# One core, two transformer blocks: the last expert's output added by a one-hot product, the final root on ScalarE, the experts' fetches and stores written out

**Trace summary.** The page is one execution under the profiler, slowest core; times in us unless marked ns, Lnnn a source line. Parts: engine busy times, 40 slices in busy tenths (PEclk is TensorE's granted clock), DMA queues, the critical chain, the costliest instruction groups (busy, mean ns, idle before and its releaser), DMA issues.

```text
span 2634.6 us, 36850 instructions
## 1 busy us (share of the span) xinstructions
PE 2442.1 (93%) x13805; PEld 1903.0 (72%) x13805; DVE 1325.5 (50%) x1990; ACT 904.9 (34%) x1700; POOL 1057.9 (40%) x1005
## 2 busy tenths in 40 slices
PE   6999899999999888899999799979989999899995
PEld 5777688888586556688888788869978897545442
DVE  3334255335364775435434665651277542667674
ACT  3344322223211674322223333331255301255452
POOL 7554444444015004444444644526732375411112
PEclk8999999999999999899999899989999899899998
DMA  4111333333242000333331211112211122399997
GB/s 131 57 49 56 90 95 96 96 95 101 67 116 69 1 1 17 97 96 103 96 96 33 76 43 47 41 48 80 80 33 33 30 90 66 136 307 349 356 357 246
DMA packets 267868, 268.50 MB, mean 102 GB/s; under 512 B 13339, under 2 KB 198518, under 8 KB 267750
## 3 DMA queue, kind: packets, MB, share of 16 engines
q1 hardware_dynamic: 262998, 253.91, 30.2%
q0 software_dynamic: 4752, 12.98, 2.0%
HBM read 256.10 MB, written 10.75 MB: 101 GB/s over the span
## 4 chain that ended last, share of the span: by engine, by line
PE 78%; DVE 8%; ACT 6%; DMA 4%; issue 3%; POOL 1%; SPq 0%; DVEq 0%; POOLq 0%; ACTq 0%
PE psum L2714 16%; PE psum L2718 16%; PE psum L2717 16%; PE psum L2280 3%; PE psum L1493 3%; PE psum L2357 2%; DMA ring_tile<-in_w_up 2%; PE psum L2423 2%; PE psum L833 2%; PE psum L835 2%; PE psum L834 2%; PE psum L2238 1%; PE psum L2243 1%; PE psum L2244 1%; PE psum L2366 1%
## 5 line engine op out<-in xcount | busy, mean ns | idle before, releaser
L2714 PE MATMUL psum<-x_hi,w_hi 128*128 128x264 f32 (+1 forms) x1536 | 525.7, 342 | 31.1 <-DVE x_lo L754 20.9
L2717 PE MATMUL psum<-x_lo,w_hi 128*128 128x264 f32 (+1 forms) x1536 | 516.0, 336 | 0.0
L2789 POOL TENSOR_TENSOR w_lo<-ring_tile,w_hi 128x1024 fp32r<-128x1024 f32 x128 | 307.2, 2401 | 384.3 <-ACT w_hi L2772 382.3
L792 POOL TENSOR_TENSOR w_hi<-ring_tile,one 128x256 fp32r<-128x256 f32 (+1 forms) x284 | 233.2, 847 | 485.5 <-PE psum L2718 450.9
L2714 PEld LDWEIGHTS psum<-x_hi,w_hi 128*128 128x128 f32 x1536 | 292.7, 191 | 68.0 <-issue 33.4
L2718 PE MATMUL psum<-x_hi,ring_tile_lo 128*128 128x264 f32 (+1 forms) x1088 | 340.3, 313 | 0.0
L2717 PEld LDWEIGHTS psum<-x_lo,w_hi 128*128 128x128 f32 x1536 | 293.1, 191 | 29.4 <-issue 1.2
L796 POOL TENSOR_TENSOR ring_tile_lo<-ring_tile,w_hi 128x256 fp32r<-128x256 f32 (+1 forms) x284 | 296.7, 1071 | 8.2
L3005 DVE TENSOR_TENSOR h<-psum,h 128x512 f32<-128x512 f32 x80 | 55.0, 691 | 337.4 <-PE psum L2718 270.1
L2772 ACT ACTIVATE w_hi<-ring_tile 128x1024 fp32r<-128x1024 f32 x128 | 135.0, 1057 | 251.7 <-PE psum L2718 240.9
L2718 PEld LDWEIGHTS psum<-x_hi,ring_tile_lo 128*128 128x128 f32 x1088 | 207.1, 190 | 11.8
(11 more groups left out here) (424 smaller groups left out, 4985.7 us busy)
## 6 DMA issues: line engine op xcount, KB each, us to landing
ring_tile<-in_mlp_w SPq DMA_DIRECT2D x128, 512.0 KB, 3.9
ring_tile<-in_w_gate SPq DMA_DIRECT2D x64, 512.0 KB, 7.2
ring_tile<-in_w_up SPq DMA_DIRECT2D x64, 512.0 KB, 6.9
ring_tile<-in_w_down SPq DMA_DIRECT2D x64, 512.0 KB, 7.6
ring_tile<-in_w_in SPq DMA_DIRECT2D x52, 512.0 KB, 3.8
ring_tile<-in_sb_w_qkv SPq DMA_DIRECT2D x24, 512.0 KB, 3.8
ring_tile<-in_nsa_w_kv SPq DMA_DIRECT2D x12, 512.0 KB, 3.6
ring_tile<-in_sb_w_o SPq DMA_DIRECT2D x8, 512.0 KB, 3.5
```

The source lines that it names most:

```text
L792: last = pool.tensor_tensor(hi[:, cols], raw[:, cols], one[:, :].broadcast_to([P, D // len(parts)]), ALU.mult)
L2714: upper = pe.matmul(dst, a_hi, b_hi, start=first, stop=False)
L2717: pe.matmul(dst, a_hi, b_lo, start=False, stop=False)
L2789: pool.tensor_tensor(lo, raw, hi.bitcast(F32), ALU.subtract).then_inc(split_w, 1)
```

**Starting point.**

| | before |
|---|---|
| median of three runs | 2636.33 us (2635.84 to 2636.38) |
| profiled execution's own time | 2636.44 us |
| span of the profile | 2634.6 us |
| mean granted PE clock, share of full | 0.968 |
| PE busy | 2442.1 us (93%) |
| DVE busy | 1325.5 us (50%) |
| ACT busy | 904.9 us (34%) |
| POOL busy | 1057.9 us (40%) |

**Task.**

```python
def expert_choice_ffn(u, w_router, w_gate, w_up, w_down):
    b, L, d = u.shape
    cap = CAPACITY_FACTOR * L // N_EXPERTS
    logits = jnp.einsum('bld,de->ble', u, w_router).astype(jnp.float32)
    aff = jax.nn.softmax(logits, axis=-1)
    top_aff, top_idx = lax.top_k(jnp.swapaxes(aff, 1, 2), cap)
    xs = jax.vmap(lambda ub, ib: ub[ib])(u, top_idx)
    hid = jax.nn.silu(jnp.einsum('becd,edf->becf', xs, w_gate)) * jnp.einsum('becd,edf->becf', xs, w_up)
    y = jnp.einsum('becf,efd->becd', hid, w_down) * top_aff[..., None].astype(u.dtype)
    return jax.vmap(lambda yb, ib: jnp.zeros((L, d), yb.dtype).at[ib.reshape(-1)].add(yb.reshape(-1, d)))(y, top_idx)
...
        h = h + expert_choice_ffn(rms_norm_2(h, g_ffn[layer]), ...)
    return rms_norm_2(h, g_final)[:, N_META:]
```

**Modification.** There are four parts.

1. PE multiplies the one-hot matrix of expert 15 by the identity, right after routing; ACT keeps the result in `last_rows` (66 x 512). Expert 15 has no store. After its outputs are in `ys`, eight products of `last_rows` and `ys` spread them over the four tiles in PSUM, and DVE adds each tile to `h`, which SP reads back once the store of expert 14 has landed.
2. The final root is taken by ACT as exp(-0.5 ln(x + eps)) right behind the square; the add and the scaling of the four tiles alternate on DVE.
3. POOL's fetches and stores of the experts are written out, with indices read straight from `pick_no`: the copies of the indices and the drains are gone. Fetches run five experts ahead of the stores in POOL's order, not four.
4. On ACT and DVE the split of expert 1's gate weights moves ahead of the tokens of expert 1 and expert 0's sigmoid and product. The later order stays as it was.

```diff
+AHEAD = 5
...
-            sp.wait_ge(ex_out, EXPERTS * 16)
+            sp.wait_ge(ex_out, (EXPERTS - 1) * 16)
             for t in range(QT):
                 sp.dma_start(h[:, t, :], y_dram[t * P:(t + 1) * P, :]).then_inc(tile_in[t], 16)
...
+            for t in range(QT):
+                last = pe.matmul(bank[5][0:CAP, t * P:(t + 1) * P], one_hot[:, (EXPERTS - 1) % 4, t, :], ident_bf[:, :], start=True, stop=True)
+            last.then_inc(fin_sq, 1)
             idle_turns_pe(pe, 2)
+
+        def last_rows_act(act):
+            act.wait_ge(fin_sq, 1)
+            act.activation(last_rows[:, :], bank[5][0:CAP, :], ACT.Copy).then_inc(fin_sq, 1)
+
+        def last_add_pe(pe):
+            pe.wait_ge(fin_sq, 2)
+            pe.wait_ge(ex_ye, EXPERTS + 1)
+            for t in range(QT):
+                for n in range(2):
+                    last = pe.matmul(bank[2 * t + n][:, :], last_rows[:, t * P:(t + 1) * P], ys[:, 1, 512 * n:512 * n + 512], start=True, stop=True)
+                last.then_inc(fin_ms, 1)
+
+        def final_act(act):
+            for t in range(QT):
+                act.wait_ge(h_upd, H_FFN + t + 1)
+                act_t.inc(act.activation(u_rows[:, t, :], h[:, t, :], ACT.Square, scale=D ** -0.5, accum_out=ssq[:, 0, t:t + 1]))
+                act.wait_ge(act_step, act_t.value())
+                act_t.inc(act.activation(rstd[:, t:t + 1], ssq[:, 0, t:t + 1], ACT.Ln, bias=eps_col[:, :]))
+                act.wait_ge(act_step, act_t.value())
+                act.activation(rstd[:, t:t + 1], rstd[:, t:t + 1], ACT.Exp, scale=-0.5).then_inc(fin_sd, 1)
+
+        def final_dve(dve):
+
+            def added(t):
+                dve.wait_ge(tile_in[t], 32)
+                dve.wait_ge(fin_ms, t + 1)
+                dve.tensor_tensor(h[:, t, :], psum[:, 2 * t:2 * t + 2, :].rearrange("p c n -> p (c n)"), h[:, t, :], ALU.add).then_inc(h_upd, 1)
+
+            def scaled(t):
+                dve.wait_ge(fin_sd, t + 1)
+                dve.scalar_tensor_tensor(h[:, t, :], h[:, t, :], rstd[:, t:t + 1], gain_bc[:, :], ALU.mult, ALU.mult).then_inc(fin_h, 1)
+
+            added(0)
+            added(1)
+            dve.wait_ge(gain_in, 48)
+            for t in range(QT):
+                scaled(t)
+                if t + 2 < QT:
+                    added(t + 2)
...
-        def ex_put(pool, i, u):
-            e = i * 2 + u
+        def ex_stored(pool, e):
+            pool.wait_ge(ex_out, e * 16)
+            pool.sem_inc(ex_done, 1)
+
+        def ex_put(pool, e):
+            if e:
+                ex_stored(pool, e)
             pool.wait_ge(ex_ye, e + 2)
-            pool.tensor_copy(no_put[:, u, :], pick_no[:, bass.ds(e, 1)])
-            pool.drain()
-            pool.indirect_dma_start(y_dram[:, :], bass.IndirectOffsetOnAxis(ap=no_put[:, u, :], axis=0), ys[:, u, :], None,
+            pool.indirect_dma_start(y_dram[:, :], bass.IndirectOffsetOnAxis(ap=pick_no[:, e:e + 1], axis=0), ys[:, e % 2, :], None,
                                     compute_op=ALU.add).then_inc(ex_out, 16)
...
             token_rows_act(act, QT)
             ex_split_act(act, "ex_first", 0, 0, 0, 0, 0)
             ex_split_act(act, "ex_first", 0, 0, 0, 0, 1)
+            last_rows_act(act)
             ex_tokens_act(act, 0, 0)
+            ex_split_act(act, "ex_loop", 0, 0, 0, 1, 0)
             ex_tokens_act(act, 0, 1)
             ex_act(act, 0, 0)
             with loop(act, EXPERTS // 2 - 1) as turn:
-                for m in range(2):
-                    ex_split_act(act, "ex_loop", 0, turn, turn, 1, m)
+                ex_split_act(act, "ex_loop", 0, turn, turn, 1, 1)
...
                 ex_act(act, turn + 1, 0)
-            for m in range(2):
-                ex_split_act(act, "ex_last", 0, 0, EXPERTS // 2 - 1, 1, m)
+                ex_split_act(act, "ex_loop", 0, turn + 1, turn + 1, 1, 0)
+            ex_split_act(act, "ex_last", 0, 0, EXPERTS // 2 - 1, 1, 1)
             ex_act(act, EXPERTS // 2 - 1, 1)
-            for t in range(QT):
-                act.wait_ge(tile_in[t], 32)
-                act.activation(u_rows[:, t, :], h[:, t, :], ACT.Square, scale=D ** -0.5, accum_out=ssq[:, 0, t:t + 1]).then_inc(fin_sq, 1)
+            act.preload_act_table_set(LN_EXP)
+            final_act(act)
...
+            ex_split_dve(dve, "ex_loop", 0, 0, 0, 1, 0)
             ex_tokens_dve(dve, 0, 1)
             ex_hid_dve(dve, 0, 0)
-            ex_split_dve(dve, "ex_loop", 0, 0, 0, 1, 0)
...
-            for e in range(4):
-                if e == EARLY:
-                    pool.wait_ge(ex_no, 2)
-                ex_get_first(pool, e)
-            ex_put(pool, 0, 0)
-            with loop(pool, EXPERTS // 2 - 2) as turn:
-                ex_get(pool, turn + 2, 0)
-                ex_put_next(pool, turn, 1)
-                ex_get(pool, turn + 2, 1)
-                ex_put_next(pool, turn + 1, 0)
-            for e in range(EXPERTS - 3, EXPERTS):
-                ex_put_next(pool, e // 2, e % 2)
-            for t in range(QT):
-                mean_sq, root = ssq[:, 0, t:t + 1], rstd[:, t:t + 1]
-                pool.wait_ge(fin_sq, t + 1)
-                pool.tensor_scalar(root, mean_sq, EPS2, None, ALU.add).then_inc(fin_ms, 1)
-                pool.wait_ge(fin_ms, t + 1)
-                pool.tensor_tensor(root, root, neg_half[:, :], ALU.pow).then_inc(fin_sd, 1)
+            for e in range(AHEAD):
+                ex_get(pool, e)
+            for e in range(EXPERTS - 1):
+                ex_put(pool, e)
+                if e + AHEAD < EXPERTS:
+                    ex_get(pool, e + AHEAD)
```

More of the change, by code:

```diff
@@ L350, in build_program @@
         pick_no = at("pick_no", [CAP, EXPERTS], XN_AT + 3040, U32)
-        no_get = at("no_get", [CAP, 2, 1], XN_AT + 3104, U32)
-        no_put = at("no_put", [CAP, 2, 1], XN_AT + 3136, U32)
         aff_now = at("aff_now", [CAP, 2, 1], XN_AT + 3168)
@@ L362, in build_program @@
         xs_lo = at("xs_lo", [P, 2, KT, CAP], STAGE_AT + 4224, F32R)
+        last_rows = at("last_rows", [CAP, SEQ], STAGE_AT + 49664)
         act_sig = at("act_sig", [CAP, EXPERT_FF], STAGE_AT + 8448)
@@ L2324, in ex_out_dve, with ex_get @@
             last.then_inc(ex_ye, 1)
-        def ex_put(pool, i, u):
-            e = i * 2 + u
+        def ex_stored(pool, e):
[4 more added lines that the diff above has]
+                ex_stored(pool, e)
             pool.wait_ge(ex_ye, e + 2)
-            pool.tensor_copy(no_put[:, u, :], pick_no[:, bass.ds(e, 1)])
-            pool.drain()
-            pool.indirect_dma_start(y_dram[:, :], bass.IndirectOffsetOnAxis(ap=no_put[:, u, :], axis=0), ys[:, u, :], None,
+            pool.indirect_dma_start(y_dram[:, :], bass.IndirectOffsetOnAxis(ap=pick_no[:, e:e + 1], axis=0), ys[:, e % 2, :], None,
                                     compute_op=ALU.add).then_inc(ex_out, 16)
[L2334 to L2340, removed]
+        def ex_get(pool, e):
+            if e in (0, EARLY):
+                pool.wait_ge(ex_no, 1 + e // EARLY)
             pool.wait_ge(ex_xt, e + 1)
@@ L2343, in ex_get_first @@
                                     bass.IndirectOffsetOnAxis(ap=pick_no[:, e:e + 1], axis=0)).then_inc(ex_x[e % 2], 16)
[L2345 to L2350, removed]
         def mm_T(pe, dst, slot, src, k0=0, k1=KT, begun=None):
@@ L2884, in _ @@
             ex_down_pe(pe, "ex_last", 12, 0, last, 1, False)
+            last_add_pe(pe)
         def ff_act(act, m, upd):
@@ L3107, in _ @@
             ex_out_dve(dve, EXPERTS // 2 - 1, 1)
-            dve.wait_ge(gain_in, 48)
-            for t in range(QT):
-                dve.wait_ge(fin_sd, t + 1)
-                dve.scalar_tensor_tensor(h[:, t, :], h[:, t, :], rstd[:, t:t + 1], gain_bc[:, :], ALU.mult, ALU.mult).then_inc(fin_h, 1)
+            final_dve(dve)
         @block.gpsimd
@@ L3149, in _ @@
                 token_pool(pool, t)
-            pool.wait_ge(ex_no, 1)
             pool.wait_ge(h_out, 32)
             pool.wait_ge(u_out, 16 * T2)
-            for e in range(4):
-                if e == EARLY:
-                    pool.wait_ge(ex_no, 2)
-                ex_get_first(pool, e)
-            ex_put(pool, 0, 0)
-            with loop(pool, EXPERTS // 2 - 2) as turn:
-                ex_get(pool, turn + 2, 0)
-                ex_put_next(pool, turn, 1)
-                ex_get(pool, turn + 2, 1)
-                ex_put_next(pool, turn + 1, 0)
-            for e in range(EXPERTS - 3, EXPERTS):
-                ex_put_next(pool, e // 2, e % 2)
-            for t in range(QT):
-                mean_sq, root = ssq[:, 0, t:t + 1], rstd[:, t:t + 1]
-                pool.wait_ge(fin_sq, t + 1)
-                pool.tensor_scalar(root, mean_sq, EPS2, None, ALU.add).then_inc(fin_ms, 1)
-                pool.wait_ge(fin_ms, t + 1)
-                pool.tensor_tensor(root, root, neg_half[:, :], ALU.pow).then_inc(fin_sd, 1)
+            for e in range(AHEAD):
[4 more added lines that the diff above has]
```

(1 more changed line is left out.)

**Effect.** Run time stayed within half a per cent, down by 0.13%.

| | before | after |
|---|---|---|
| three runs ahead of the change, median | 2636.33 us | |
| 20 runs each, side by side, median | 2633.14 us (2631.16 to 2636.6) | 2629.59 us (2625.98 to 2635.11) |
| ratio after / before, 95% interval | | 0.9987 (0.9981 to 0.9993) |
| profiled execution's own time | 2636.44 us | 2628.29 us |
| span of the profile | 2634.6 us | 2626.5 us |

The kernel became faster by 0.13%, 3.5 us by the medians. The two profiled executions are 8.15 us apart. That is more than twice the measured change: only one of the 20 runs of before took longer than its profile, and the profile of after lies 1.3 us under its median.

The account below looks back on a forecast made before the run. The prediction took a serial chain to bound the end, PE's wait for DVE the start, and saturated transfers the middle; 7.3 us at the end and 1.2 at the start sum to 8.5 us less: 2628 us, range 2624.5 to 2632.5.

Parts of the forecast that it names:

- 7.3 of them at the end: Kernel end: read-back waits only for expert 14's store, so the last scaling ends near 2624.3, not 2631.56; 7.3 us saved.
- 1.2 at the start of the expert stage: Stage start: with the split moved ahead, PE starts when expert 0's product is done, about 1.2 us sooner.
- the eight new products cost 0.44 us each: Last add at the end: eight new products at 0.44 us each, first tile's pair there at 2612.4.
- DVE setting the pace: Kernel end, from the first tile's pair at 2612.4: DVE, not PE, limits the adds and scalings, 10.3 us.
- not 0.9: Kernel end: expert 15's ys at about 2611.5, the first tile's pair for the add at 2612.4.
- DVE's eight steps: Kernel end: four adds and four scalings on DVE at about 1.3 us each, 10.3 us.
- the gaps between them: Kernel end: last square and root, 1.06 us plus an estimated 0.8 us, leave a gap of 1.5 us.
- The middle: no change forecast: Between start and end: transfers saturated, no bytes taken from the 14 periods, freed POOL work off the path; no gain.
- the rival of the forecast: Saturated stage: earlier fetches collide with stores and weights, 1 us more for each of 15 experts, 2643 us; slower: chance 0.05.
- The chances: Whole kernel: faster by over 0.2% 0.78, within 0.2% 0.17, slower by over 0.2% 0.05.

**Why the prediction came out half right.**

The forecast was 8.5 us less, 7.3 of them at the end and 1.2 at the start of the expert stage. Measured were 3.5 us by the medians of 20 runs. Over three sets (20, 12 and 11 runs of the kernel after) the means lie 3.95, 4.89 and 3.16 us under those of before, weighted by runs 4.0 us.

**Main cause of the outcome.** The kernel is faster since the way from the last expert's output rows to the end of the span shrank from 23.14 us to 16.16 us where PE's clock held. With the one-hot add and the root on ScalarE put in alone, this end was 16.16 us too, and the kernel took 0.9961 (0.9945 to 0.9977) of the time of before.

It gained only about half of the forecast. Over the three profiles of the kernel after, the time from the first cast of the affinities to the end is 371.01, 378.55 and 371.45 us, on average 373.67, against 377.63 in the one profile of before: 3.96 less. That this meets the 4.0 us of the times is in part luck, with three profiles 7.5 us apart. By sections this mean is 5.50 us less in the end, 1.34 us more between the down products of experts 0 and 14, and 0.19 us more ahead of them (0.01 us is rounding). So of the 4.5 us that are missing, 1.8 lie in the end, 1.4 at the start and 1.3 in the stage between.

In the end it is mostly PE's clock (1.5 of the 1.8 us). Where its granted clock falls to its lower level behind the 1.66 us gap ahead of the last add, the eight products take 13.07 us instead of 7.10, and the end is 20.66 us. Of the five profiles with the new end and with PE's gaps left open, the clock fell in two and held in three; of the three with the gap filled by spare products it held in all, with ends of 16.13 to 16.16 us. Three of three against three of five doesn't show that filling the gap keeps the clock up, and the times don't either: the two sets with the gap filled lie 5.6 and 3.8 us under before by their means, the kernel after 4.0.

**The end: 7.3 us forecast.** The mechanism was right: the read-back runs beside expert 15's down product, no store of expert 15 is waited for, and the root has left GpSimd. With the clock up, 6.98 us came. The step that failed is the cost of the eight products that add the last expert's rows, "the eight new products cost 0.44 us each", with DVE setting the pace. A product is two instructions of 0.44 us, so they cost 0.89 us each, and PE sets the pace of the first two adds: DVE waits 2.21 and 0.49 us for them. The first add began 2.20 us behind the last rows and not 0.9. With the full clock this cost little, since two other terms were too large: DVE's eight steps took 10.0 us and not 10.3, and the gaps between them 0.9 us and not 1.5. But it put 7.1 us of PE work on the path, and PE's clock with it. That the clock could fall there was not thought of; 4.5 us of the 7.0 are then lost.

**The start: 1.2 us forecast, none came.** The forecast was that PE would start expert 1 as soon as expert 0's product is done, if the split no longer stands behind it. But the split now stands ahead of the sigmoid on ScalarE and waits there for the fourth gate tile to land, so expert 0's product itself comes later: 54.10 us after the first cast of the affinities and not 52.38. In eight profiles with the new order expert 1's first product starts 53.72 us after the first cast on average, in three with the old order 53.63 us.

**The middle: no change forecast.** The stage between the two down products is 271.85 us on average in the six profiles with the written-out fetches and stores (269.19 to 274.91) and 270.22 us in the five without (269.27 to 271.39). With these fetches and stores alone the time was 0.9988 (0.9977 to 1.0) of before. So a cost of 1.6 us is possible and not shown. One effect of these stores is plain, and it was not forecast. Without copy and drain, nearly every second store starts 0.2 to 0.4 us behind the start of a run of weight subtractions on DVE, and in all six profiles 6 or 7 of the 15 or 16 stores take 2.18 to 5.61 us on GpSimd. In the five profiles without them one store of 77 took 2.16 us, and all others 1.48 to 1.85 us. Whether this lengthens the stage stays open: the two shortest stages with these stores (269.19 and 269.76 us) have seven and six of the long ones. What is shown is that the rival of the forecast, 1 us more for each of 15 experts, is too large: the longest stage is 5.6 us longer than that of before.

**The level.** The forecast of 2628 us started from 2636.33 us, the median of three runs. Twenty runs of the same kernel have a median of 2633.14 us. The measured 2629.59 us lies close to the forecast and inside the range by luck, as two errors cancel: a start 3.2 us too high, and a gain taken about twice too large. The chances gave 0.78 to a gain of over 0.2% and 0.17 to what came, 0.13%.

**What stays open.** Which executions let the clock fall, and why: the rows ahead of the gap look alike in both cases. Whether the written-out fetches and stores cost anything. And what made the one-hot add and the root on ScalarE alone 3.9 us faster than all four parts on the same chip (standard error 1.5 us).

**What to carry to other kernels.**

A trace of one execution beside a trace of another gives a change per section, but not the change of the kernel: here the pair of traces said 8.15 us, the runs 3.5. Compare several profiles of each version section by section, from a point that the change doesn't touch. Work that is moved to PE at the end of the critical path brings PE's clock onto the path, so cost it at both levels. Look also at what starts sooner when a delay is taken out: here it was stores that then ran into another engine's work. And count a row's instructions against the calls in the code: `x16` were eight products.

**What the runs showed of the hardware.**

The clock at the end is not a fixed property of the program. The same last row of instructions, with the same 1.66 us of idle time ahead and a granted clock of 1.00 up to there, gave eight products in 7.10, 7.11 and 7.10 us in three profiles and in 13.07 and 12.36 us in two. The mean product is 0.89 us at the upper level (2.4 GHz) and up to 1.63 us where most of the row ran at the lower (1.2 GHz). Once the clock had fallen, within 2 us of the row's start, it stayed at 0.50 to the end of the row, with PE busy throughout. The Trainium skill, "TensorE: Matmul & The Clock Gate", section "What's actually happening", says that the gate knows only these two levels, and that at a kernel's start the number of products at the lower one differs from run to run of the same kernel. The traces show the two levels, and such a difference at a fall: 7.10 and 13.07 us for one row of one kernel.

A store on GpSimd takes 1.5 us or up to 5.6 us, and the long ones go along with what VectorE does at the time. Both kinds from the timeline of the kernel after:

```profile
2497.23 0.42 DVE L2358 COPY hid_T<-psum 128x264 f32<-128x264 f32 x1
2497.61 1.48 POOL L2377 DMA_INDIRECT y_dram<-ys,pick_no  x1 [16.44 <-DVE ys L2366]
...
2510.29 4.62 DVE L2306 TENSOR_TENSOR ring_tile_lo<-ring_tile,ex_w_hi 128x1024 fp32r<-128x1024 f32 x4
2510.68 5.59 POOL L2377 DMA_INDIRECT y_dram<-ys,pick_no  x1 [10.31 <-DVE ys L2366]
```

The long one begins 0.39 us behind the start of four subtractions of weights on VectorE, each with two inputs in SBUF, and ends at 2516.27, 1.4 us behind them. All stores of over 2 us in the eleven profiles begin 0.2 to 0.5 us behind the start of such subtractions. The Trainium skill, "SBUF — State Buffer", section "SBUF: two separate sides", says that VectorE and GpSimd share a pair of ports as an exclusive lock: a VectorE instruction with two inputs in SBUF that starts first holds it against a GpSimd instruction that reads SBUF, and that one blocks. The 5.59 against 1.48 us agree with that if the store reads its row numbers, which lie in SBUF, by these ports. That they are the cause is not shown: in the kernel before, a store that began 2.20 us into four such subtractions took 1.63 us.
